# An expert ring of ten 2 MB slots becomes one of twenty 1 MB pieces

**Trace summary.** How to read it: one execution, slowest core, us unless ns; L and a number is a source line. 1 busy time by engine, 2 the same in 40 slices (tenths; PEclk the granted TensorE clock), 3 DMA queues, 4 the chain that set the end, 5 groups by cost and what they waited for, 6 DMA issues and landing times. The chain is left out here.

```text
span 3375.8 us, 50493 instructions
## 1 busy us (share of the span) xinstructions
PE 3141.2 (93%) x19855; PEld 2291.3 (68%) x19855; DVE 1842.4 (55%) x3043; ACT 1241.5 (37%) x2119; POOL 331.8 (10%) x334
## 2 busy tenths in 40 slices
PE   7999999999789989999998798989999999989999
PEld 6777888878644433333433675779998765879997
DVE  6873566763433343323322466558873377569873
ACT  5673667762200000000000435434442325435442
POOL 0000322210000000000000000211210000302210
PEclk9999999999889999999999899899999999899999
DMA  5332222234679999999999420023333320023332
GB/s 137 86 81 83 75 64 75 69 88 144 259 302 430 429 430 429 430 430 430 429 430 423 113 69 13 5 83 93 110 112 100 90 62 1 6 88 101 113 108 92
DMA packets 354652, 600.36 MB, mean 178 GB/s; under 512 B 70224, under 2 KB 304496, under 8 KB 329712
## 3 DMA queue, kind: packets, MB, share of 16 engines
q1 hardware_dynamic: 349088, 590.53, 47.7%
q0 software_dynamic: 4608, 4.21, 0.4%
q10 hardware_dynamic: 720, 2.36, 0.2%
HBM read 599.14 MB, written 4.19 MB: 179 GB/s over the span
## 5 line engine op out<-in xcount | busy, mean ns | idle before, releaser
L1912 PE MATMUL ex_gp<-ex_W,ex_XT 128*64 128x512 f32 x1024 | 242.3, 628 | 46.5 <-DMA ex_W<-in_w_expert_gate_dram 45.2
L1912 PE MATMUL ex_up<-ex_W,ex_XT 128*64 128x512 f32 x1024 | 226.7, 595 | 13.7 <-DMA ex_W<-in_w_expert_up_dram 13.7
L1944 PE MATMUL ex_yp<-ex_W,ex_hT 128*64 128x512 f32 x1024 | 226.8, 595 | 0.8 <-ACT ex_hT L1990 0.8
L1912 PEld LDWEIGHTS ex_gp<-ex_W,ex_XT 128*64 128x64 f32 x1024 | 86.4, 144 | 200.7 <-issue 198.9
L328 PE MATMUL ff_bk<-ff_hc_p,f_hi 128*128 128x256 f32 x704 | 197.5, 281 | 11.2 <-DVE f_lo L3720 5.0
L279 DVE TENSOR_TENSOR b_lo<-b_raw,b_hi 128x1024 fp32r<-128x1024 f32 (+1 forms) x121 | 147.8, 1229 | 109.0 <-ACT b_hi L270 108.7
L329 PE MATMUL ff_bk<-ff_hc_p,f_hi 128*128 128x256 f32 x704 | 196.2, 279 | 0.0
L330 PE MATMUL ff_bk<-ff_hc_p,f_lo 128*128 128x256 f32 x704 | 196.2, 279 | 0.0
L1912 PEld LDWEIGHTS ex_up<-ex_W,ex_XT 128*64 128x64 f32 x1024 | 77.7, 137 | 147.8 <-issue 147.8
L270 ACT ACTIVATE b_hi<-b_raw 128x1024 fp32r<-128x1024 f32 (+1 forms) x121 | 125.8, 1049 | 118.1 <-PE mg_bk L330 51.8
L1978 DVE TENSOR_TENSOR x_res<-x_res,ex_xtp 128x512 f32<-128x512 f32 x64 | 41.1, 683 | 233.7 <-PE ex_xtp L1904 233.7
(11 more groups left out here) (696 smaller groups left out, 8562.6 us busy)
## 6 DMA issues: line engine op xcount, KB each, us to landing
ex_W<-in_w_expert_gate_dram SPq DMA_DIRECT2D x64, 2048.0 KB, 36.9
ex_W<-in_w_expert_up_dram SPq DMA_DIRECT2D x64, 2048.0 KB, 36.6
ex_W<-in_w_expert_down_dram SPq DMA_DIRECT2D x64, 2048.0 KB, 37.2
b_raw<-in_w_in_dram SPq DMA_DIRECT2D x88, 512.0 KB, 3.7
f_raw<-in_w_gate_up_dram SPq DMA_DIRECT2D x66, 512.0 KB, 4.6
f_raw<-in_w_down_dram SPq DMA_DIRECT2D x44, 512.0 KB, 3.7
gw_raw<-in_w_gate_up_dram SPq DMA_DIRECT2D x22, 512.0 KB, 3.7
m_raw<-in_w_in_dram SPq DMA_DIRECT2D x20, 512.0 KB, 3.7
```

What stands on the lines that cost most here:

```text
L1912: ins = pe.matmul(ps[part[e], :], XT[b][:, q, part[e]], row_view(slots[e], KD)[:, q, :], start=(q == 0), stop=(q == KD - 1))
L1944: ins = pe.matmul(y_ps[s][part[e], :], hT[:, q, part[e]], row_view(slots[e], HT)[:, q, s * 512:(s + 1) * 512], start=(q == 0), stop=(q == ...
```

**Starting point.**

| what | value |
|---|---|
| median of 3 runs | 3379.95 us (3373.75 to 3381.47) |
| the profiled execution, its span | 3377.57 us, 3375.8 us |
| first gate product to end of the last landing | about 944 to 1857 us |
| expert loads | 192 of 2048 KB, median 36.6 to 37.2 us from issue to landing |
| HBM read over the span | 599.14 MB, 179 GB/s |
| gate, up, down matmuls, busy | 242.3, 226.7, 226.8 us |
| issued from 856.69 to 859.27 us, in this order | residual x (2 MB, rows of 4 KB), w_out tile (512 KB, rows of 2 KB), down (2 MB), w_out tile, gate (2 MB), w_out tile |
| transfers issued from 3236.40 us on | 22 w_down tiles of 512 KB, rows of 2 KB, within 102.28 us |

**Task.**

```python
MOE_EXPERTS, MOE_TOP_K, MOE_HIDDEN, D_MODEL, SEQ = 64, 2, 512, 1024, 512
...
def expert_block(args):
    xblk, e = args
    hid = jax.nn.silu(xblk @ w_gate[e]) * (xblk @ w_up[e])
    return hid @ w_down[e]
...
out = jnp.zeros((n_tok, d), jnp.float32).at[buf_tok].add(yb.astype(jnp.float32) * buf_w[:, None])
```

**Patch.** A slot is split into two pieces of 1 MB, with a transfer and a semaphore for each. For gate and up a piece is the first or second half of each partition's rows (8 KB runs); for down it is the first or second 512 columns of each row (four runs of 2 KB per partition). A product waits for the two pieces of its first half, runs that half, signals, and goes on likewise with the second half; SyncE reissues a piece when its half product has signalled. The order of the loads within a pair becomes: first halves of both experts, then second halves, for gate, up and down.

```diff
     def __init__(self, k, top, w_gate, w_up, w_down):
         self.weights, self.top = (w_gate, w_up, w_down), top
         self.slots = [k.over(f"ex_W{i}", [P, 4096], F32, self.place(i)) for i in range(self.OWN)]
-        self.loaded = [k.nc.alloc_semaphore(name=f"ex_loaded{i}") for i in range(self.SIZE)]
+        self.loaded = [k.nc.alloc_semaphore(name=f"ex_loaded{i}") for i in range(2 * self.SIZE)]
 
     def place(self, i):
 
@@ -1790,11 +1790,24 @@
         self.rows = k.sb("h2", [P, NT, D], F32, ctx)
         self.slots.append(k.over(f"ex_W{self.OVER_ROWS}", [P, 4096], F32, rows_at))
 
+    def piece(self, i):
+
+        return self.slots[i // 2][:, i % 2 * 2048:i % 2 * 2048 + 2048]
+
+    def load_piece(self, sp, m):
+
+        (p, kind), side, e = divmod(m // (2 * GR), 3), m // GR % 2, m % GR
+        w, to = self.weights[kind][GR * p + e], self.piece(m % (2 * self.SIZE))
+        if kind < 2:
+            src = w.rearrange("(p k) n -> p (k n)", p=P)[:, side * 2048:side * 2048 + 2048]
+        else:
+            src, to = w.rearrange("(p k) n -> p k n", p=P)[:, :, side * 512:side * 512 + 512], to.rearrange("p (k n) -> p k n", n=512)
+        sp.dma_start(to, src).then_inc(self.loaded[m % (2 * self.SIZE)], 16)
+
     def load(self, sp, n):
 
-        p, kind, e = n // (3 * GR), n // GR % 3, n % GR
-        src = self.weights[kind][GR * p + e].rearrange("(p k) n -> p (k n)", p=P)
-        sp.dma_start(self.slots[n % self.SIZE][:], src).then_inc(self.loaded[n % self.SIZE], 16)
+        self.load_piece(sp, 2 * n)
+        self.load_piece(sp, 2 * n + 1)
 
     def load_over_h(self, sp):
 
@@ -1805,9 +1818,9 @@
 
         self.load(sp, self.OVER_ROWS)
 
-    def main_loads(self, slot):
-
-        return (3 * E - slot + self.SIZE - 1) // self.SIZE * 16
+    def main_loads(self, i):
+
+        return (6 * E - i + 2 * self.SIZE - 1) // (2 * self.SIZE) * 16
 
 
 class JoinRoom:
@@ -1842,9 +1855,9 @@
 
     nc = k.nc
     HT = EH // P
-    RING = W.SIZE
+    RING = 2 * W.SIZE
     with ExitStack() as ctx:
-        ring, loaded = W.slots, W.loaded
+        loaded = W.loaded
         dbl = lambda n, s, dt=F32: [k.sb(f"ex_{n}{i}", s, dt, ctx) for i in range(2)]
         XT = dbl("XT", [P, KD, P])
         Yhi, Ylo = (k.sb(f"ex_Y{part}", [P, D], F32R, ctx) for part in ("hi", "lo"))
@@ -1870,20 +1883,19 @@
 
         part = [slice(e * CAP, (e + 1) * CAP) for e in range(GR)]
 
-        def row_view(slot, rows):
-
-            return ring[slot][:].rearrange("p (k n) -> p k n", k=rows)
-
-        def main_slots(p, kind):
-
-            at = [GR * (3 * p + kind) + e for e in range(GR)]
-            return [n % RING for n in at], [n // RING * 16 + 16 for n in at]
-
-        def extra_slots(j, kind):
-
-            at = [GR * kind + e for e in range(GR)]
-            fills = [(3 * GR - n % RING + RING - 1) // RING for n in at]
-            return [n % RING for n in at], [j * (16 * f) + (W.main_loads(n % RING) + n // RING * 16 + 16) for n, f in zip(at, fills)]
+        def rows_of(i):
+
+            return W.piece(i).rearrange("p (k n) -> p k n", n=512)
+
+        def main_pieces(p, kind, side):
+
+            at = [GR * (2 * (3 * p + kind) + side) + e for e in range(GR)]
+            return [m % RING for m in at], [m // RING * 16 + 16 for m in at]
+
+        def extra_pieces(j, kind, side):
+
+            at = [GR * (2 * kind + side) + e for e in range(GR)]
+            return at, [j * 16 + (W.main_loads(m) + 16) for m in at]
 
         def turn_x(pe, p, b, rnd):
             pe.wait_ge(gathered[b], rnd * 16 + 16)
@@ -1904,24 +1916,27 @@
                     ins = pe.matmul(banks[s][t][:], S[:, t * P:(t + 1) * P], y[:, s * 512:(s + 1) * 512], start=(n == 0), stop=(n == 1))
                 ins.then_inc(j_done, 1)
 
-        def product(pe, ps, b, slots, counts):
-            for e in range(GR):
-                pe.wait_ge(loaded[slots[e]], counts[e])
-            for q in range(KD):
+        def product(pe, ps, b, at, kind, done):
+            for side in range(2):
+                pieces, counts = at(kind, side)
                 for e in range(GR):
-                    ins = pe.matmul(ps[part[e], :], XT[b][:, q, part[e]], row_view(slots[e], KD)[:, q, :], start=(q == 0), stop=(q == KD - 1))
-            return ins
+                    pe.wait_ge(loaded[pieces[e]], counts[e])
+                for r in range(KD // 2):
+                    q = side * KD // 2 + r
+                    for e in range(GR):
+                        ins = pe.matmul(ps[part[e], :], XT[b][:, q, part[e]], rows_of(pieces[e])[:, r, :], start=(q == 0), stop=(q == KD - 1))
+                ins.then_inc(done, 1)
 
         def gate(pe, p, b, at):
             pe.wait_ge(xt_taken, p + 1)
             if not isinstance(p, int) or p >= 1:
                 pe.wait_ge(silu_done, p)
-            product(pe, g_ps, b, *at(0)).then_inc(g_ready, 1)
+            product(pe, g_ps, b, at, 0, g_ready)
 
         def up(pe, p, b, at):
             if not isinstance(p, int) or p >= 1:
                 pe.wait_ge(hid_ready, p)
-            product(pe, u_ps, b, *at(1)).then_inc(u_ready, 1)
+            product(pe, u_ps, b, at, 1, u_ready)
 
         def turn_hidden(pe, p):
             pe.wait_ge(hid_ready, p + 1)
@@ -1930,18 +1945,18 @@
             ins.then_inc(h_turned, 1)
 
         def down(pe, p, b, at):
-            slots, counts = at(2)
             if not isinstance(p, int) or p >= 1:
                 pe.wait_ge(y_lo, p * 2)
-            for e in range(GR):
-                pe.wait_ge(loaded[slots[e]], counts[e])
             pe.wait_ge(ht_taken, p + 1)
             for s in range(2):
                 if s and (not isinstance(p, int) or p >= 1):
                     pe.wait_ge(j_taken, p * 8)
+                pieces, counts = at(2, s)
+                for e in range(GR):
+                    pe.wait_ge(loaded[pieces[e]], counts[e])
                 for q in range(HT):
                     for e in range(GR):
-                        ins = pe.matmul(y_ps[s][part[e], :], hT[:, q, part[e]], row_view(slots[e], HT)[:, q, s * 512:(s + 1) * 512], start=(q == 0), stop=(q == HT - 1))
+                        ins = pe.matmul(y_ps[s][part[e], :], hT[:, q, part[e]], rows_of(pieces[e])[:, q, :], start=(q == 0), stop=(q == HT - 1))
                 ins.then_inc(y_ready, 1)
 
         def take_x(v, p, b):
@@ -1951,7 +1966,7 @@
             ins.then_inc(xt_taken, 1)
 
         def make_hid(v, p):
-            v.wait_ge(u_ready, p + 1)
+            v.wait_ge(u_ready, p * 2 + 2)
             v.wait_ge(silu_done, p + 1)
             v.tensor_tensor(hid[:], hid[:], u_ps[:], ALU.mult).then_inc(hid_ready, 1)
 
@@ -1978,7 +1993,7 @@
                 v.tensor_tensor(x, x, banks[s][t][:], ALU.add).then_inc(j_taken, 1)
 
         def silu(a, p):
-            a.wait_ge(g_ready, p + 1)
+            a.wait_ge(g_ready, p * 2 + 2)
             if not isinstance(p, int) or p >= 1:
                 a.wait_ge(h_turned, p)
             a.activation(hid[:], g_ps[:], ACT.Silu).then_inc(silu_done, 1)
@@ -2001,19 +2016,25 @@
         with nc.Block() as block:
             @block.sync
             def _(sp):
-                ends, per_pair = (g_ready, u_ready, y_ready), (1, 1, 2)
+                ends = (g_ready, u_ready, y_ready)
                 ropes[0].load(sp)
-                for s in range(RING, 3 * E):
-                    kind, p = (s - RING) // GR % 3, (s - RING) // (3 * GR)
-                    sp.wait_ge(ends[kind], (p + 1) * per_pair[kind])
-                    W.load(sp, s)
+                for m in range(RING, 6 * E):
+                    (p, kind), side = divmod((m - RING) // (2 * GR), 3), (m - RING) // GR % 2
+                    sp.wait_ge(ends[kind], 2 * p + side + 1)
+                    W.load_piece(sp, m)
 
                 def body(j, b, i):
                     sp.wait_ge(y_ready, (j + PAIRS) * 2)
                     x = [sp.value_load(xexp[0:1, ds(j * GR + e, 1)], min_val=0, max_val=E - 1) for e in range(GR)]
-                    for s in range(3 * GR):
-                        sp.dma_start(ring[s][:].rearrange("p (a n) -> p a n", a=1), W.weights[s // GR][ds(x[s % GR], 1)].rearrange("a (p k) n -> p a (k n)", p=P)).then_inc(loaded[s], 16)
-                sp.wait_ge(g_ready, PAIRS)
+                    for m in range(6 * GR):
+                        kind, side, e = m // (2 * GR), m // GR % 2, m % GR
+                        w = W.weights[kind][ds(x[e], 1)]
+                        if kind < 2:
+                            src, to = w.rearrange("a (p k) n -> p a (k n)", p=P)[:, :, side * 2048:side * 2048 + 2048], W.piece(m).rearrange("p (a n) -> p a n", a=1)
+                        else:
+                            src, to = w.rearrange("a (p k) n -> p (a k) n", p=P)[:, :, side * 512:side * 512 + 512], rows_of(m)
+                        sp.dma_start(to, src).then_inc(loaded[m], 16)
+                sp.wait_ge(g_ready, 2 * PAIRS)
                 back.load_norms(sp)
```

(4 more changed lines are left out.)

**Estimate beforehand.** The prediction took the full DMA queue at 430 GB/s to bound the expert stage. It summed -8 us at the stage's start and end and +20 us of rate to +12 us, 3392 us, 8 times in 10 between 3368 and 3416 us.

**Effect.** New time over old: 1.0055, so slower.

| | before | changed |
|---|---|---|
| median | 3374.21 us (5 runs, 3372.39 to 3381.47) | 3395.76 us (5 runs, 3392.63 to 3400.69) |
| ratio, 95% interval | | 1.0055 (1.0041 to 1.007) |
| span of the profiled execution | 3375.8 us | 3391.5 us |

The account below looks back on a forecast made before the run.

Parts of the forecast that it names:

- That transfers and not TensorE bind: Expert stage, about 963 to 1857 us: DMA engines full at 430 GB/s, 29.3 us loading against some 27 us TensorE work per pair.
- The term of the rate: Middle of the expert stage: shorter runs lower full engines from 430 to 420 GB/s, 2.3%, about +20 us over 30.3 reloaded pairs.
- The lone transfers of 2 KB rows: Down weights at the 325 GB/s per full share of transfers running alone: some +95 us, taken as an upper bound.
- The start: Beginning of the expert stage: halves of the 9.45 us first gate product let the first reload issue about 4.7 us earlier.
- The end: Last gate product of the expert stage: only its second half follows the landing of its weights, about 3.5 us saved.
- The half products as a whole: Both ends of the expert stage: earlier first reload and shorter work after the last gate weights land, together -8 us.
- The sum: Whole kernel: -8 us at the stage's two ends and +20 us from the lower transfer rate give +12 us, 3392 us.
- The forecast's rival: Expert stage: 2 KB packets cost a full queue nothing, leaving -8 us, 3372 us; faster by over 0.2% had chance 0.2.

**Why the prediction was right.**

**The main cause.** The kernel became slower because the weight transfers, which set the pace of the expert stage, run at 419 GB/s in place of 430. They do so because runs of 16 KB became runs of 8 KB (gate, up) and 2 KB (down): with shorter runs alone (2 KB in six of the ten slots of the kernel before), in one transfer a load as before, whole products and the source read in order, the rate fell to 416 GB/s and the kernel took 3410.92 us against 3379.35 us. By the bytes moved and the packets (one for each run of a partition), each packet more cost 4.7 to 5.5 ns of a full DMA engine. The half products are not the cause: with the transfers of the change and whole products the rate was the same 419 GB/s. Nor is the shorter queue, in which loads land 15 to 22 us after their issue in place of 37: at the start of the stage of the kernel before loads landed after 13.8 to 14.4 us, and from 963 to 983 us it moved 429 GB/s.

**That transfers and not TensorE bind** held. The DMA engines stayed full (share 1.03), and TensorE's waits for the gate weights grew from 45.2 to 60.7 us.

**The term of the rate** was forecast as 2.3% of 29.3 us for each of 30.3 pairs loaded in the stage (192 loads less the ten of the first filling, six a pair), +20 us, by a stretch before the change, 860 to 870 us, in which 4 KB, 2 KB and 16 KB runs passed mixed at 420 GB/s. Measured: 30.01 - 29.28 = 0.73 us a pair, times 30.3 pairs, 22 us. The row was short and mixed. Its packets, put at 4.5 KB on average by the order of issue, were 5.0 KB by the trace (836 packets for 4.20 MB), against 4.1 KB of the changed loads. That ten such microseconds gave the loss to within 2 us is in part luck. On the fixed cost the Trainium skill, page "DMA: Bandwidth & Descriptors", section "Why small descriptors are slow (HBM only)", says that on trn2 the bus inside the DMA engine adds about 3 cycles to each packet. If that bus runs at the 850 MHz that the page's section "Where 436 GB/s comes from" gives for the fabric, this would be an estimate of 3.5 ns. The runs agree in kind; in size the measurement decides, 4.7 to 5.5 ns.

**The lone transfers of 2 KB rows**, 104 GB/s at share 0.32 or 325 GB/s for a full share, gave the forecast a cost of +95 us, which it rightly took as an upper bound only. Two kernels with whole products and two transfers a load, with down runs of 8 KB and of 2 KB, take 29.54 and 30.00 us a pair. By this step of 0.46 us the 4.19 MB of down weights of a pair in a full queue take a third of 29.54 us and that, 10.31 us: an estimate of 407 GB/s, and not 325. The share of a queue with one transfer at a time holds time that a full queue hides.

**The start** was a term that was mis-sized: by halves the first reload was to be issued 4.7 us earlier, half of the first gate product. Measured: it comes 6.30 us after the start of that product in place of 9.49 us, 3.2 us earlier (3.8 us against the kernel with the transfers of the change and whole products). The two halves of this product are not alike. It begins at a low granted clock (0.63 in 944 to 953 us of the changed kernel, between the levels 1.2 and 2.4 GHz, after a stretch from 920 to 944 us in which TensorE was busy for 10.14 of 24 us at 0.50), and its matmuls take up to 1.11 us each at first and 0.59 us later, so that its first half takes most of the 9.69 us; the up product behind it takes 7.03 us.

**The end** was put at 3.5 us, because of the last gate product only the second half would follow the landing of its weights. The size held, 3.4 us, but the place was wrong. In the kernel before, the last up product, behind that gate product, waits another 1.58 us for weights of its own, so an earlier end of the gate product would have been waited out there. What is kept comes from the up product: the last down product ends 17.55 us after the last wait for up weights in the kernel before and 14.12 us after it in the changed one, where only half an up product is left to run. The half products as a whole, -8 us in the forecast, were worth 7.2 us: with all transfers and packets of the change and whole products the stage, from the first gate product to the end of the last down product, took 944.7 us, with half products 937.4 us. The medians of the two kernels, taken beside different runs of the kernel before, were 3401.39 and 3395.76 us.

**The sum** of +12 us was added to 3379.95 us, the median of the three runs of the kernel before that were known then. So 3392 us came within 3.8 us of the measured 3395.76 us; five runs of the kernel before have a median of 3374.21 us, and that part of the agreement is luck. As a difference the forecast was low: the ratio's interval is 13.8 to 23.6 us of the 3374.21 us, and the medians lie 21.5 us apart. In the profiled executions the stage grew by 15.0 us, which 22.1 us of rate less 3.2 us at the start and 3.4 us at the end nearly give, 15.5 us. What lies between these 15.0 us and the 21.5 us of the medians was not assigned.

**The forecast's rival**, that packets of 2 KB cost a full queue nothing and the start and end stand alone at 3372 us, fell: the start and end did win about 7 us, but the packets took 22 us.

**What to carry to other kernels.**

Where a full queue of transfers sets the pace, halving the pieces to begin and to free earlier wins once, at the ends of the stage, while shorter runs are paid for by every packet: here about 7 us won against 22 us lost. Split a weight tile along the axis that keeps the longest contiguous run for each partition; with the down pieces cut by rows, 8 KB runs, the kernel took 3380.97 us against 3376.58 us of the kernel before: most of the loss gone, and still nothing won. Before such a change, find a stretch of the trace in which packets of the new size pass through a full queue; a rate from lone transfers overstates the cost.

**What the runs showed of the hardware.**

Transfers of 64 partitions with runs of 16 KB, two for each load, moved 217 GB/s in place of 430, while the DMA share still read 1.01; the profiled execution took 4061.61 us. A full share thus does not say that a transfer runs at the full rate. The Trainium skill, page "DMA: Bandwidth & Descriptors", section "The descriptor swizzle", has partitions 0 to 63 on the even and 64 to 127 on the odd ones of 16 ports; half of the ports would move half, by an estimate from the 430 GB/s 215 GB/s, and the 217 GB/s agree, though no run varied the ports alone. In the same run TensorE, busy for 453.82 of 800 us in place of 745.18, was granted a clock of 0.77 in place of 0.98, between its levels of 1.2 and 2.4 GHz.

The queue held fewer bytes when packets were short. Between 1013 and 1813 us the median from issue to landing was about 37 us for 16 KB runs over 128 partitions, 26.5 us for 8 KB and 15 to 22 us with 2 KB runs; at 430 and 419 GB/s this is an estimate of 16 MB under way before and 6 to 9 MB in the changed kernel. The last four issues of down transfers in the changed kernel took SyncE 23.69 us, as its timeline shows:

```profile
1841.86 2.28 SPq L1805 DMA_DIRECT2D ex_W<-in_w_expert_up_dram  x4
1844.18 23.69 SPq L1805 DMA_DIRECT2D ex_W<-in_w_expert_down_dram  x4
```

Here it cost nothing that the runs show, since the DMA engines stayed full (share 1.01 from 1850 to 1860 us); a kernel that issues other work from SyncE would meet it.
